# Moving three chunks of the modulation vector's computation from the retention layer's gates to the second layer's shared values

**Profile.** How to read it: one execution, slowest core, us unless ns; L and a number is a source line. 1 busy time by engine, 2 the same in 40 slices (tenths; PEclk the granted TensorE clock), 3 DMA queues, 4 the chain that set the end, 5 groups by cost and what they waited for, 6 DMA issues and landing times.

```text
span 2918.3 us, 32758 instructions
## 1 busy us (share of the span) xinstructions
PE 2864.9 (98%) x12724; PEld 2310.4 (79%) x12724; DVE 1829.6 (63%) x2261; ACT 1045.2 (36%) x1341; POOL 338.2 (12%) x486
## 2 busy tenths in 40 slices
PE   6999999999999999999999999999999999999999
PEld 5888888777777888888888787866767888888887
DVE  8865567555558777686765254245454877767673
ACT  5211233322234333333335334344244433333331
POOL 0000000100001000111120010132031100011110
PEclk9999999999999999999999999999999999999999
DMA  7675556743312544754413323465252254475431
GB/s 246 228 256 202 188 178 210 275 158 116 105 44 97 173 159 157 258 179 138 138 44 116 116 81 130 141 147 121 69 120 79 98 173 159 159 266 172 135 137 58
DMA packets 193139, 439.58 MB, mean 151 GB/s; under 512 B 13105, under 2 KB 83172, under 8 KB 192996
## 3 DMA queue, kind: packets, MB, share of 16 engines
q0 software_dynamic: 61616, 222.34, 22.9%
q1 hardware_dynamic: 131380, 215.27, 22.1%
HBM read 314.09 MB, written 123.34 MB: 150 GB/s over the span
## 4 chain that ended last, share of the span: by engine, by line
PE 94%; DVE 3%; ACT 2%; issue 1%; DMA 0%; POOL 0%; DVEq 0%; ACTq 0%; POOLq 0%
PE ps L2706 8%; PE ps L2707 8%; PE ps L2708 8%; PE ps L2879 6%; PE ps L2877 6%; PE ps L2875 6%; PE ps L3007 4%; PE ps L2502 4%; PE ps L2498 4%; PE ps L2501 4%; PE ps L2458 3%; PE ps L2464 3%; PE ps L2461 3%; PE ps L2632 3%; PE ps L2636 3%; PE ps L2635 3%
## 5 line engine op out<-in xcount | busy, mean ns | idle before, releaser
L2875 PE MATMUL ps<-z_hi,w_hi 128*128 128x512 f32 x768 | 298.8, 389 | 0.0
L2877 PE MATMUL ps<-z_lo,w_hi 128*128 128x512 f32 x768 | 298.8, 389 | 0.0
L2879 PE MATMUL ps<-z_hi,w_lo 128*128 128x512 f32 x768 | 298.8, 389 | 0.0
L2706 PE MATMUL ps<-h_hi,w_hi 128*128 128x512 f32 x576 | 224.4, 390 | 0.0
L2708 PE MATMUL ps<-h_hi,w_lo 128*128 128x512 f32 x576 | 224.1, 389 | 0.0
L2707 PE MATMUL ps<-h_lo,w_hi 128*128 128x512 f32 x576 | 224.1, 389 | 0.0
L2498 PE MATMUL ps<-z_hi,w_hi 128*128 128x512 f32 x512 | 203.5, 398 | 0.0
L2502 PE MATMUL ps<-z_hi,w_lo 128*128 128x512 f32 x512 | 199.4, 390 | 0.0
L2501 PE MATMUL ps<-z_lo,w_hi 128*128 128x512 f32 x512 | 199.2, 389 | 0.0
L1577 DVE TENSOR_TENSOR w_lo<-w_raw,w_hi 128x2048 fp32r<-128x2048 f32 x52 | 118.9, 2287 | 121.3 <-ACT w_hi L1036 121.3
L1905 DVE SCALAR_TENSOR_TENSOR xT<-ps,ada,xT 128x512 f32<-128x512 f32 x128 | 93.9, 748 | 147.4 <-PE ps L2502 147.4
(11 more groups left out here) (398 smaller groups left out, 6573.4 us busy)
## 6 DMA issues: line engine op xcount, KB each, us to landing
t_s<-misc POOLq DMA_DIRECT2D x28, 1792.0 KB, 6.9
misc<-t_s POOLq DMA_DIRECT2D x98, 512.0 KB, 4.2
misc<-w_ada SPq DMA_DIRECT2D x84, 512.0 KB, 6.8
w_raw<-w_mlp_in SPq DMA_DIRECT2D x32, 1024.0 KB, 5.7
w_raw<-ret_w_in SPq DMA_DIRECT2D x24, 1024.0 KB, 6.7
x_s<-xT SPq DMA_DIRECT2D x12, 1024.0 KB, 7.4
xT<-x_s SPq DMA_DIRECT2D x12, 1024.0 KB, 11.1
a_bufs<-w_mlp_out SPq DMA_DIRECT2D x12, 1024.0 KB, 22.6
```

The lines of the kernel that those rows point to most:

```text
L2706: MM(out, hi, b_hi[:, k, :], start=k == 0 and i in (0, 1, 3), stop=False, skip_group_check=True)
L2875: MM(bank[at + m], hi, ring_b(z_hi, slot)[:, cols], start=first and i not in (2, 4, 5), stop=False, skip_group_check=True)
L2877: MM(bank[at + m], hi, ring_b(z_lo, slot)[:, cols], start=False, stop=False, skip_group_check=True)
L2879: mm = MM(bank[at + m], lo, ring_b(z_hi, slot)[:, cols], start=False, stop=last, skip_group_check=True)
```

**Timings so far.**

- time, median of 3 runs (lowest to highest): 2922.97 us (2920.25 to 2930.45)
- the profiled execution's own time: 2919.89 us
- its span: 2918.3 us
- TensorE (PE) busy: 2864.9 us, 98%
- VectorE (DVE) busy: 1829.6 us, 63%
- ScalarE (ACT) busy: 1045.2 us, 36%
- chain that ended last: PE, DVE, ACT: 94%, 3%, 2%

**Reference program.**

```python
c_act = jax.nn.silu(c)
for layer in range(DEPTH):
    if layer == N_A:
        k_sh, v_sh, f_sh = shared_kv(x, c_act, kv_norm_gain, kv_w_ada, kv_b_ada, kv_w, forget_bias, k_norm_gain)
    ada = c_act @ w_ada[layer] + b_ada[layer]
    sh1, sc1, g1, sh2, sc2, g2 = jnp.split(ada, 6, axis=-1)
    h = ada_modulate(x, norm_mix_gain[layer], sh1, sc1)
    ...
    x = x + g1[:, None, :] * mix
    h = ada_modulate(x, norm_mlp_gain[layer], sh2, sc2)
    x = x + g2[:, None, :] * sq_relu_mlp(h, w_mlp_in[layer], w_mlp_out[layer])
```

**Modification.** The twelve chunks are given turns, and an order says which chunk has which turn. Turns 2 to 4 stand in the keys, 5 to 8 in the values, 9 and 10 in the gates, and 11 to 13 (chunks 9 to 11) in the shared values of the second layer. In that last stage the ring has three places (`misc` rows 1, 3 and 4), the accumulator is a row of `low_tiles`, and the sums go to bank 2 (turn 13: bank 4, in the output gates). The waits on `ada_read` are renumbered, and the places of tiles and reads in the instruction streams move.

```diff
-ADA_GROUPS = ((2,), (3,), (4,), (5,), (6,), (7,), (8,), (9,), (10,), (11,), (12,), (13,))
+ADA_ORDER = {2: 2, 3: 3, 4: 4, 5: 5, 6: 6, 7: 7, 8: 12, 9: 13, 10: 8, 11: 9, 12: 10, 13: 11}
...
-            slot = n % (4 if n < ADA_WIDE else 2)
+            slot = n % 4 if n < 56 else n % 2 if n < 72 else 1 + n % 3
...
+            fv_pair(0)
+            fv_pair(1)
+            for j in range(2):
+                sp.wait_ge(qk_hi_saved[j], 64)
+            sp.wait_ge(qk_lo_done, 8)
+            ada_loads(11, 0, 3)
+            fv_pair(2)
+            ada_loads(11, 3, 8)
+            fv_pair(3)
+            ada_loads(12, 0, 4)
+            fox_pair(0)
+            ada_loads(12, 4, 8)
+            ada_loads(13, 0, 2)
+            fox_pair(1)
+            ada_loads(13, 2, 8)
...
-            def qk_trip(i, before=None):
-                for j in range(4):
-                    if j % 2 == 0:
-                        prep(i * 2 + (W_QK + j // 2 + 1), (j // 2 + 1) % 2)
-                    if before and j == 1:
-                        before()
-                    ada_tiles(i + 2, *((0, 3), (3, 6), (6, 8), (8, 8))[j])
-                    if j == 3:
-                        ada_lane_columns(i)
-                    if j % 2:
-                        rotary(i * 4, j - 1)
+            def fourth_trip():
+                prep(W_QK + 7, 1)
+                ada_tiles(4, 3, 7)
+                rotary(12, 0)
+                ada_lane_columns(3)
+                ada_tiles(4, 7, 8)
+                prep(W_V, 0)
+                rotary(12, 2)
...
             def v_trip(i):
                 prep(i * 2 + (W_V + 1), 1)
-                ada_tiles(i + 6, 0, 8)
+                ada_tiles(i + 5, 0, 8)
                 if i < 3:
                     prep(i * 2 + (W_V + 2), 0)
+            ada_lane_columns(4)
             v_trip(0)
...
             for q in range(NG):
-                chunk = 10 + q // 2
...
-                if q and q % 2 == 0:
-                    ada_lane_columns(chunk - 3, ada_ps_g)
-                for k in range(4 * (q % 2), 4 * (q % 2) + 2):
-                    ada_tile(chunk, k)
+                if q == 4:
+                    ada_lane_columns(9, ada_ps_g)
+                ada_tiles(9 + q // 4, q % 4 * 2, q % 4 * 2 + 2)
...
-            for n in range(1, 5):
-                prep(W_FV + n, n % 2)
+            prep(W_FV + 1, 1)
+            ada_tiles(11, 0, 8)
+            prep(W_FV + 2, 0)
+            ada_tiles(12, 0, 5)
+            ada_lane_columns(11, ada_ps_fv)
+            prep(W_FV + 3, 1)
+            ada_tiles(12, 5, 8)
+            ada_tiles(13, 0, 4)
+            prep(W_FV + 4, 0)
             for j in range(4):
                 dve.wait_ge(stage_dma[j], E_FV)
             modulation(3, ADA1 + 8, MIX0_G + 8)
-            normed(3, 0, 16)
+            normed(3, 0, 8)
+            ada_lane_columns(12, ada_ps_fv)
+            normed(3, 8, 16)
+            ada_tiles(13, 4, 8)
...
+            ada_sums(4)
             for i in range(4):
-                pe.wait_ge(ada_read, i + 6)
-                v_unit(i, W_V, A_V, V_ORDER, lambda: ada_sums(i + 4, ada_ps=ada_ps_v))
+                pe.wait_ge(ada_read, i + 5)
+                v_unit(i, W_V, A_V, V_ORDER, lambda: ada_sums(i + 5, ada_ps=ada_ps_v))
...
-            with pe.Fori(0, 2) as i:
-                v_unit(i, W_FV, A_FV, FV_ORDER, upper_free=(hvar_ready, 8))
+            for i in range(2):
+                if i:
+                    pe.wait_ge(ada_read, 12)
+                v_unit(i, W_FV, A_FV, FV_ORDER, lambda: ada_sums(11 + i, ada_ps=ada_ps_fv), upper_free=(hvar_ready, 8))
+            pe.wait_ge(ada_read, 13)
```

More of the change, by code:

```diff
@@ L181, in build @@
         ada_ring = [misc[:, at, :] for at in (0, 1, 3, 4)]
-        ada_acc = misc[:, 2, :]
+        ada_acc, ada_acc_up = misc[:, 2, :], low_tiles[:, 1, :]
         ada_part = low_tiles[:, 1, HALF:S].rearrange("p (a n) -> p a n", n=2 * P)
@@ L208, in build @@
         ada_ps, ada_ps_v, ada_ps_g = bank[6], bank[0], bank[3]
+        ada_ps_fv, ada_ps_og = bank[2], bank[4]
         def stat_ps(a, hf):
@@ L453, in build @@
         SUM_OF = {3: 0, 4: 1, 2: 2, 5: 3}
-        ADA_WIDE = 64
         ada_slot, ada_held, ada_count = [], [], []
         for n in range(96):
-            slot = n % (4 if n < ADA_WIDE else 2)
+            slot = n % 4 if n < 56 else n % 2 if n < 72 else 1 + n % 3
             ada_held.append(max((e for e in range(n) if ada_slot[e] == slot), default=None))
@@ L614, in half_pair, with ada_load @@
                 return w[j * 512:(j + 1) * 512, bass.ds(col, 512)].rearrange("(k p) n -> p k n", p=P)
-            def ada_load(chunk, k):
-                n = (chunk - 2) * 8 + k
+            def ada_load(turn, k):
+                n, chunk = (turn - 2) * 8 + k, ADA_ORDER[turn]
                 if ada_held[n] is None:
@@ L627, in ada_load, with ada_loads @@
                 sp.dma_start(ada_ring[ada_slot[n]], w[k * P:(k + 1) * P, col:col + 1024]).then_inc(ada_loaded[ada_slot[n]], 16)
-            def ada_loads(chunk, first, last):
+            def ada_loads(turn, first, last):
                 for k in range(first, last):
-                    ada_load(chunk, k)
+                    ada_load(turn, k)
             def load_slab(g):
@@ L662, in _ @@
             key_pair(3)
[L663 to L667, removed]
+            ada_loads(2, 0, 4)
+            key_pair(4)
+            ada_loads(2, 4, 8)
+            key_pair(5)
+            ada_loads(3, 0, 4)
+            key_pair(6)
+            ada_loads(3, 4, 8)
+            key_pair(7)
+            ada_loads(4, 0, 4)
+            value_pair(W_V)
+            ada_loads(4, 4, 8)
+            value_pair(W_V + 1)
             for n in range(4):
@@ L672, in _ @@
                     value_pair(W_V + 2 * i + 2 + j)
-                    ada_loads(6 + i, 4 * j, 4 * j + 4)
+                    ada_loads(5 + i, 4 * j, 4 * j + 4)
             def load_gate(q):
@@ L683, in _ @@
                 load_gate(j)
-                ada_loads(9, 4 * j, 4 * j + 4)
+                ada_loads(8, 4 * j, 4 * j + 4)
             for q in range(NG):
-                ada_loads(10 + q // 2, q % 2 * 4, q % 2 * 4 + 2)
+                ada_loads(9 + q // 4, q % 4 * 2, q % 4 * 2 + 2)
                 if q + 2 < NG:
@@ L692, in _ @@
                     load_pair(W_RET + j, j, out_pair(ret_w_out, 0, j), first=True)
-                ada_loads(10 + q // 2, q % 2 * 4 + 2, q % 2 * 4 + 4)
             sp.wait_ge(c_added, added(0, NG - 1, 3))
@@ L774, in _, with fv_pair, fox_pair @@
                     load_pair(i * 2 + (W_FK + j), j, in_pair(kv_w, i * 512 + 256 * j))
[L775 to L780, removed]
+            def fv_pair(n):
+                load_pair(W_FV + n, n % 2, half_pair(kv_w, n % 2, n // 2 * 512 + 1024))
+            def fox_pair(n):
+                load_pair(W_FQ + n, n % 2, in_pair(fox_w_in, n * 256))
+            fv_pair(0)
[13 more added lines that the diff above has]
+            ada_loads(13, 2, 8)
+            for n in range(2, 8):
+                fox_pair(n)
             def save_max(h):
@@ L1578, in prep, with ada_tile @@
                     .then_inc(lo_done, 1)
-            def ada_tile(chunk, k):
-                n = (chunk - 2) * 8 + k
+            def ada_tile(turn, k):
+                n = (turn - 2) * 8 + k
                 dve.wait_ge(ada_loaded[ada_slot[n]], ada_count[n])
-                raw = ada_ring[ada_slot[n]]
+                raw, acc = ada_ring[ada_slot[n]], ada_acc if turn < 11 else ada_acc_up
                 if k == 0:
-                    dve.wait_ge(ada_turned, chunk - 1)
-                    ins = TS(ada_acc, raw, c_act[:, 0:1], None, ALU.mult)
+                    dve.wait_ge(ada_turned, turn - 1)
+                    ins = TS(acc, raw, c_act[:, 0:1], None, ALU.mult)
@@ L1588, in ada_tile @@
                 else:
                     dve.wait_ge(ada_acc_done, n)
-                    ins = STT(out=ada_acc, in0=raw, scalar=c_act[:, k:k + 1], in1=ada_acc,
-                              op0=ALU.mult, op1=ALU.add)
+                    ins = STT(out=acc, in0=raw, scalar=c_act[:, k:k + 1], in1=acc, op0=ALU.mult, op1=ALU.add)
                 ins.then_inc(ada_acc_done, 1)
                 if k == KT - 1:
[L1594 to L1601, removed]
@@ L1603, in ada_tiles, with ada_turn @@
-            def ada_tiles(chunk, first, last):
+                    ada_turn(turn, acc)
+            def ada_turn(turn, acc):
+                dve.wait_ge(ada_acc_done, turn * 8 - 8)
+                nc.vector.tensor_reduce(ada_lanes[:], acc.rearrange("p (b n) -> p b n", n=32), AX.X, ALU.add,
+                                        apply_transpose=True).then_inc(ada_turned, 1)
+            def ada_tiles(turn, first, last):
                 for k in range(first, last):
-                    ada_tile(chunk, k)
@@ L1607, in ada_lane_columns @@
-            def ada_lane_columns(g, src=ada_ps):
-                dve.wait_ge(ada_ps_done, g + 1)
```

(79 more changed lines are left out.)

**Estimate beforehand.** TensorE was taken to bound the kernel, busy 98% of the span, so only its waits count. 8.0 + 1.6 - 2.5 + 0.5 = +7.6 us, about 2930.5 us, 8 in 10 between 2925 and 2936.

**After the run.** Slower: a run takes 0.67% more time than it did.

With the change the kernel took 2942.26 us (median of 6 runs, 2940.14 to 2945.02), before it 2923.04 us (median of 6, 2920.25 to 2930.45): a ratio of 1.0067, 95% interval 1.0056 to 1.0079. It is slower by about 19 us.

A forecast was written before the change was run, and what follows sets the result against it.

The forecast's parts named there:

- only TensorE's waits count: Whole kernel: TensorE is busy 98% of the span, its arithmetic unchanged, so only what makes it wait matters.
- The gain in the gates: Gates: TensorE's three waits for a chunk's reduction go away, taking off 2.5 us.
- The seam from keys to values: Keys to values: the sums' read falls behind the last rotary, so TensorE stands 8.0 us, all on the path.
- The 1.6: Keys to values, after the wait: clock 0.68 over 5 us, as after an earlier 2.3 us wait, costs about 1.6 us.
- The strongest way to the other side: Keys to values: VectorE reads early, hiding the wait; only 2.5 and 0.8 us gains remain, 2919.7 us; no separate chance given.
- the third: Shared values: 24 moved tiles, about 32 us, find room in VectorE's idle time; 0.5 us added.
- just in time: Shared values, before the second unit: three-place ring and some 6 us transfers make the read barely timely; 0.5 us added.

**Why the prediction was wrong.**

The main cause: three places in VectorE's instruction order made TensorE stand 8.9, 6.9 and 4.3 us, and after each of them its clock was low for a few microseconds. With all three orders mended and the three chunks still moved, the kernel took 2919.39 us instead of 2942.26 (before: about 2922.3). The forecast was +7.6 us: 8.0 of standing still and 1.6 of low clock where the values follow the keys, 2.5 off in the gates, 0.5 in the shared values of the second layer. In the traces these places show 8.1 and 2.6, 2.5 off, and 15.0; smaller items on either side nearly cancel.

- That only TensorE's waits count, its arithmetic being the same, held: the span grew by 23.2 us, of which 15.9 us are standing still and 7.3 us slower matmuls.
- The gain in the gates, 2.5 us, held: the three waits for a chunk's reduction are gone. With the three losses taken out the kernel came 2.9 us below the kernel before (0.13%, interval 0.03 to 0.23%), which is of that size; no run isolates it.
- The seam from keys to values was read rightly. Predicted were 8.0 us of standing still and 1.6 us of low clock, because the read of the last key chunk's sums, for which the first value unit waits, stands behind a rotary embedding that waits for the eviction of the last key unit. The wait rose from 0.8 to 8.9 us (8.1), and the low clock cost 2.6 us. (The 1.6 was taken from a stretch behind a 2.3 us wait before the change; behind the same wait the changed kernel and the four others ran at 1.00, so that reading was an unsure base for a term that came out as 2.6.) With that read alone put ahead of the rotary the kernel came back to 2929.29 us and the wait to 0.8. The strongest way to the other side, that VectorE makes the read early, did not happen: VectorE sat idle for 9.11 us, and the sums were ready about 1 us before the end of that time, but VectorE ran its instructions in the order of the program, and the rotary was ahead.
- The step that failed is the third, that the moved tiles cost next to nothing where they went: in the shared values VectorE had idled 16.28 us before one weight split, so 24 tiles of about 1.35 us "find room", and 0.5 us was added. The room was there, but in sum over the stage, not where the instructions were put. It cost 6.9 + 4.3 us of waits and, by the pace of the first 12 matmuls behind each (4.45 and 4.76 us instead of 2.72), 3.8 us of low clock: 15 us in place of 0.5.
- Of these the larger part was not in the forecast at all. Four tiles and a reduction, 8.0 us, were placed between the normalised input and the forget gates' scan, ahead of the split that the second query pair waits for. Before the change that split ended 0.85 us before TensorE needed it, with hardly a wait to be seen, so all but about 1 us of the 8.0 came through. The forecast measured VectorE's idle time before the splits in the middle of the stage and never asked how much slack the last one had. With these tiles alone put into earlier idle stretches the wait left the list and the kernel took 2932.25 us.
- The other, the read of a chunk's sums that the second unit of the shared values waits for, had been called just in time with three places for the tiles and transfers of some 6 us, and priced at 0.5 us. It came 4.3 us late, because the two tiles ahead of it waited for transfers (2.64 and 3.97 us) while the DMA engines were busy 0.99 of the time; the later of the two took 9.2 us from issue to landing. With the read alone two tiles earlier that wait was gone and the kernel took 2937.84 us. A place that is "just in time" behind a transfer that shares the DMA engines needs a price of several microseconds, or a range that reaches there.

What stays open: why the read in the shared values came only 2.5 us late, not 4.3, in the kernels where only the order at the end of the keys or only the last four tiles were changed. In the second of these everything that was moved stands behind that read in VectorE's order, so the move can't have brought it forward by order. The transfers ahead of it landed at other times; with one traced execution of each kernel it is not shown whether that belongs to the kernel or to the execution.

**What to carry to other kernels.**

Work moved to an engine that is idle 38% of the time is free only if it is put where that engine is idle and nothing ordered behind it is due; look for the instruction behind it that another engine waits for, and read from the trace how long before its need it ended, also where no wait shows. A read that only releases another engine goes as far forward in the queue as its data allow, ahead of anything that waits for a third engine. And a wait of several microseconds on a busy TensorE is to be priced with the low clock after it (here 1.7 to 2.6 us for each of three waits of 4.3 to 8.9 us).

**What the runs showed of the hardware that was not expected.**

Short waits were followed by a low clock in some executions and not in others. Before the change, 2.3 us of standing still at about 1632 us were followed by 0.68 over 5 us; the same wait of 2.3 us in all five other kernels was followed by 1.00. A wait of 2.0 us at the start of the heads was followed by eight matmuls in 5.37 us in the changed kernel (0.69 over 570 to 575 us) and in three of the four others, and in 3.67 us, at full clock, in the kernel with the seam mended. In that kernel a wait of 2.5 us lies in a stretch of 20 us at 0.91 (1660 to 1680 us); in the kernel with the last tiles moved the wait of 2.5 us lies in a stretch that shows 1.00. All waits of 4.3 us and more within the busy part were followed by a low clock. No run here tells what decides it for the short ones.

The spread of one kernel's times goes with this clock: of 22 executions of the kernel before, the seven with a mean granted clock of 0.997 took 2919.5 to 2920.7 us, and the six with 0.994 took 2923.7 to 2926.3 us. So a difference of 2 or 3 us between two single executions need not come from a change in the kernel.
